# Uniting the gathered sets' sums by pairs of rounded products in place of plain fp32 ones

## The diff under test

VectorE multiplies each whole set by the row `g2`. ScalarE rounds each set's result to fp32r into `sums_hi` (in the places of three gather buffers), and VectorE subtracts that from the result and leaves the remainder, rounded, in `sums_lo`, in place of `yacc`. `sel_back` is rounded into `sel_r`. For each set and piece TensorE then makes two fp32r products, with the rounded part and with the remainder, in place of one fp32 product. `sel_r` lies behind `sel_back` in SBUF, where gates of later `v` blocks are, so the wait ahead of the load of `sel_back` is for `p0_free(144.5)`, not `p0_free(143)`: with 160 gates of 4 bytes to a block that is 108 finished `v` blocks, not 105. The store and load of `g2` follow in the same queue.

```diff
         sel_back = at("sel_back", 141.5, [SETS, P])
+        sel_r = at("sel_r", 143, [SETS, P], F32R)
+        sums_hi = [at(f"sums_hi{i}", kb, [D], F32R) for i, kb in enumerate((197.5, 205.5, 61.5))]
+        sums_lo = at("sums_lo", 173.5, [SETS, D], F32R)
...
             def row_sums(u):
 
                 for s_ in range(SETS):
-                    pe.wait_ge(s_yg, s_ + 1 if s_ < SETS - 1 else SETS + u)
-                    mm(banks(2 * u, 512), sel_back[:, s_], yacc[:, s_, quarter(u)], start=(s_ == 0), stop=False,
+                    pe.wait_ge(s_yg, SETS + s_ + 1)
+                    mm(banks(2 * u, 512), sel_r[:, s_], sums_hi[s_][:, quarter(u)], start=(s_ == 0), stop=False,
+                       skip_group_check=True)
+                    mm(banks(2 * u, 512), sel_r[:, s_], sums_lo[:, s_, quarter(u)], start=False, stop=False,
                        skip_group_check=True)
...
                 if j == 2:
                     pe.wait_ge(s_dg2, 1)
                     pe.wait_ge(s_yzero, 1)
-                    pe.wait_ge(s_selb, 16)
+                    pe.wait_ge(s_selr, 1)
...
-            act.wait_ge(s_vmm, p0_free(143))
+            act.wait_ge(s_vmm, p0_free(144.5))
             act.dma_start(sel_back[:], sel[:, 1]).then_inc(s_selb, 16)
             act.wait_ge(s_modv, 4)
             act.dma_start(gain_dram[1:2].rearrange("o (k p) -> p (o k)", p=P), modv[:, 5, :],
                           allow_slow_non_contiguous=True).then_inc(s_g2d, 16)
             act.wait_ge(s_g2d, 16)
             act.dma_start(g2row[:], gain_dram[1:2].to_broadcast([P, D])).then_inc(s_g2, 16)
+
+            act.wait_ge(s_selb, 16)
+            A(sel_r[:], sel_back[:], ACT.Copy).then_inc(s_selr, 1)
+            for s_ in range(SETS):
+                act.wait_ge(s_yg, s_ + 1)
+                A(sums_hi[s_][:], yacc[:, s_], ACT.Copy).then_inc(s_yghi, 1)
...
             dve.wait_ge(s_g2, 16)
-            for s_ in range(SETS - 1):
+            dve.wait_ge(s_used, N_TAKES)
+            for s_ in range(SETS):
                 V.tensor_tensor(yacc[:, s_], yacc[:, s_], g2row[:], ALU.mult).then_inc(s_yg, 1)
-            dve.wait_ge(s_used, N_TAKES)
-            for u in range(4):
-                V.tensor_tensor(yacc[:, SETS - 1, quarter(u)], yacc[:, SETS - 1, quarter(u)], g2row[:, quarter(u)],
-                                ALU.mult).then_inc(s_yg, 1)
+            for s_ in range(SETS):
+                dve.wait_ge(s_yghi, s_ + 1)
+                V.tensor_tensor(sums_lo[:, s_], yacc[:, s_], sums_hi[s_][:].bitcast(F32), ALU.subtract).then_inc(s_yg, 1)
```

More of the change, by code:

```diff
@@ L397, in hybrid_block @@
                                                         sem("y_low_columns_zero"), sem("g2_diagonal"), sem("y_rows_in_psum"))
-        s_sel, s_selb, s_gidxf, s_rep, s_grep, s_hrowd, s_hrep, s_yg = (
+        s_sel, s_selb, s_gidxf, s_rep, s_grep, s_hrowd, s_hrep, s_yg, s_yghi, s_selr = (
             sem("selection_loaded"), sem("selection_back_loaded"), sem("row_numbers_float"), sem("numbers_spread"),
-            sem("gates_by_row"), sem("h_rows_stored"), sem("h_rows_by_set"), sem("row_sums_times_g2"))
+            sem("gates_by_row"), sem("h_rows_stored"), sem("h_rows_by_set"), sem("row_sums_times_g2"), sem("row_sums_hi"),
+            sem("selection_rounded"))
         s_xf, s_rstd2, s_o1 = sem("x2_times_norm"), sem("last_rstd"), sem("second_rows_out")
```

## The program it belongs to

```python
def peer_ffn(h, wq, subkeys, u_tab, v_tab):
    ...
    ids = jnp.take_along_axis(cand_i, best_pos, axis=-1)
    g = jax.nn.softmax(best_s, axis=-1)
    def block(args):
        xb, idb, gb = args
        ub = jnp.take(u_tab, idb, axis=0)
        act = jax.nn.gelu(jnp.einsum('tkd,td->tk', ub, xb).astype(jnp.float32))
        vb = jnp.take(v_tab, idb, axis=0)
        return jnp.einsum('tk,tkd->td', (gb * act).astype(xb.dtype), vb)
    ...
# in reference():
        x = x + g2 * peer_ffn(h, peer_wq[l], peer_subkeys[l], peer_u[l], peer_v[l])
    return rms_norm(x, final_norm)
```

## Baseline

| | |
|---|---|
| median of 3 runs | 1893.58 us (1893.5 to 1895.4) |
| profiled execution: its own time | 1891.61 us |
| profiled execution: span of the trace | 1889.8 us |
| TensorE busy (share of the span) | 1762.6 us (93%) |
| VectorE busy | 1064.3 us (56%) |
| ScalarE busy | 259.1 us (14%) |
| chain that ended last: TensorE, DMA, VectorE | 53%, 40%, 5% |
| `row_sums` products (L808), TensorE busy | 11.0 us, 24 instructions |
| granted TensorE clock, 1820 to 1853 us | 1.00 |

### Profiler output for the unedited kernel

The page is one execution under the profiler, slowest core; times in us unless marked ns, Lnnn a source line. Parts: engine busy times, 40 slices in busy tenths (PEclk is TensorE's granted clock), DMA queues, the critical chain, the costliest instruction groups (busy, mean ns, idle before and its releaser), DMA issues.

```text
span 1889.8 us, 26620 instructions
## 1 busy us (share of the span) xinstructions
PE 1762.6 (93%) x11476; PEld 1664.3 (88%) x11476; DVE 1064.3 (56%) x1396; ACT 259.1 (14%) x487; POOL 253.5 (13%) x211
## 2 busy tenths in 40 slices
PE   8999999998999988889999999999988888899997
PEld 6888888877999988889988899999888878899996
DVE  6668574685868777774555543254445555404512
ACT  2012401535522111110000000000000000000002
POOL 0000000000000012212222132121112222202200
PEclk9999999999999999989999999999998899999999
DMA  9999897586448789989999999999999999999971
GB/s 391 422 420 416 338 308 315 204 348 254 173 162 281 265 340 339 364 342 359 422 422 422 421 420 421 381 410 421 421 421 421 421 421 421 421 377 422 420 255 45
DMA packets 95517, 672.99 MB, mean 356 GB/s; under 512 B 12608, under 2 KB 13040, under 8 KB 14816
## 3 DMA queue, kind: packets, MB, share of 16 engines
q1 hardware_dynamic: 51072, 366.46, 48.5%
q0 software_dynamic: 29040, 208.50, 27.5%
q10 hardware_dynamic: 15312, 96.68, 13.2%
HBM read 665.41 MB, written 6.18 MB: 355 GB/s over the span
## 4 chain that ended last, share of the span: by engine, by line
PE 53%; DMA 40%; DVE 5%; ACT 1%; issue 1%; SPq 0%; ACTq 0%; DVEq 0%
PE ps L511 25%; PE ps L794 17%; DMA wraw<-vtab 17%; DMA wraw<-wst 11%; DMA gat<-utab,gidx 7%; DMA mod_first<-wmod 6%; DVE gat L1527 2%; PE ps L500 1%; PE ps L501 1%; PE ps L502 1%; PE ps L650 1%; PE ps L651 1%; PE ps L652 1%; DVE mod_first L1217 1%; PE ps L808 1%
## 5 line engine op out<-in xcount | busy, mean ns | idle before, releaser
L511 PE MATMUL ps<-h,wraw 128*128 128x160 f32 (+1 forms) x4160 | 590.9, 302 | 20.6 <-DMA wraw<-wst 9.7
L511 PEld LDWEIGHTS ps<-h,wraw 128*128 128x128 f32 x4160 | 573.5, 191 | 32.1 <-ACT act_u L1063 13.8
L1538 DVE SCALAR_TENSOR_TENSOR yacc<-gat,pact,yacc 128x2048 f32<-128x2048 f32 x96 | 225.6, 2349 | 202.9 <-DMA gat<-vtab,gidx 201.5
L1527 DVE SCALAR_TENSOR_TENSOR gat<-gat,hrep 128x2048 f32<-128x2048 f32 x96 | 219.6, 2291 | 198.0 <-DMA gat<-utab,gidx 198.0
L794 PE MATMUL ps<-p,wraw 128*128 128x160 f32 x2048 | 297.5, 307 | 30.5 <-DMA wraw<-vtab 30.5
L794 PEld LDWEIGHTS ps<-p,wraw 128*128 128x128 f32 x2048 | 289.2, 196 | 38.0 <-DMA wraw<-vtab 38.0
L794 PE MATMUL ps<-p,vmore 128*128 128x160 f32 x2048 | 291.7, 304 | 18.8 <-DMA vmore<-vtab 18.8
L794 PEld LDWEIGHTS ps<-p,vmore 128*128 128x128 f32 x2048 | 284.4, 193 | 24.7 <-DMA vmore<-vtab 24.6
L1650 POOL DMA_INDIRECT gat<-vtab,gidx x96 | 137.1, 1428 | 469.6 <-DVE yacc L1538 434.7
L511 PE MATMUL ps<-hid,wraw 128*128 128x256 f32 x832 | 180.7, 379 | 0.0
L511 PEld LDWEIGHTS ps<-hid,wraw 128*128 128x128 f32 x832 | 157.9, 190 | 21.0
(11 more groups left out here) (264 smaller groups left out, 1376.6 us busy)
## 6 DMA issues: line engine op xcount, KB each, us to landing
wraw<-wst SPq DMA_DIRECT2D x131, 1024.0 KB, 10.1
wraw<-wst ACTq DMA_DIRECT2D x71, 1024.0 KB, 8.0
wraw<-vtab SPq DMA_DIRECT2D x64, 1024.0 KB, 32.8
vmore<-vtab SPq DMA_DIRECT2D x64, 1024.0 KB, 31.9
mod_ring<-wmod SPq DMA_DIRECT2D x58, 1024.0 KB, 11.0
mod_first<-wmod SPq DMA_DIRECT2D x22, 1024.0 KB, 20.0
g_ring<-wmod ACTq DMA_DIRECT2D x16, 1024.0 KB, 12.5
x<-xT SPq DMA_DIRECT2D x4, 512.0 KB, 5.5
```

What stands on the lines that cost most here:

```text
L511: r = mm(ps_w[k % 2][:, 0:T - low], wraw[:, j, kk, :], src[:, kk, low:T], start=(kk == 0), stop=(kk == KD - 1))
L1527: V.scalar_tensor_tensor(gat[slot][:], gat[slot][:], 1.0, hrep[:, s_], ALU.mult, ALU.mult, accum_out=dots[:, s_, k:k + 1]).then_inc(s_used, 1)
L1538: V.scalar_tensor_tensor(yacc[:, s_], gat[slot][:], pact[:, s_, k:k + 1], yacc[:, s_], ALU.mult, ALU.add).then_inc(s_used, 1)
```

## Measured

Run time stayed within half a per cent, down by 0.24%.

The changed kernel took 1889.9 us (median of 20 runs, 1884.5 to 1897.4) against 1895.6 us of the kernel before (20 runs, 1890.4 to 1899.7) in the same sessions: ratio 0.9976, 95% interval 0.9964 to 0.9987, 0.24% faster. The interval leaves a gain between 0.13% and 0.36%. Single executions of either kernel lie 9 to 13 us apart, so only the ratio of many runs shows a difference of 5 us.

The account below looks back on a forecast made before the run. The prediction took TensorE to bound the kernel from about 1820 us to the end. Its terms summed as 1893.6 - 4.9 (row sums) + 0.2 (stall) = 1888.9 us, with a range of 1886.9 to 1891.5 us.

Parts of the forecast that it names:

- TensorE bounds the end, so what the row sums lose comes off the time: From about 1820 us to the end, waits run through TensorE without a gap until the last piece; four pieces save 4.9 us.
- Six fp32r products take an estimated 1.34 us: Row sums of a piece on TensorE: 1.34 us at 0.22 us each, against 2.57 us in fp32, saving 1.23 us.
- The move of the wait costs 0.2 us: Store of g2 13.05 us later, last remainder at 1855.8 us, TensorE wanting it at 1854.9: stall up to 0.9, counted 0.2.
- The prediction's reason for a shorter store: Store of g2: gathers end before 1800 us, so a later store should meet less traffic and be shorter than 59 us.
- The way to slower that the prediction named: Store of g2 takes 68 us, not 59; TensorE stands some 10 us before the first piece; 1898 us; slower, chance 0.04.
- VectorE's and ScalarE's new work lies in idle time: All else new on ScalarE and VectorE costs nothing; their work behind a piece still fits beneath the next one.

## Review

### Why the prediction was right in its time, and where a term was off

The prediction was 1888.9 us, 4.7 us less than before, with a chance of 0.70 for a gain over 0.2%. Measured were 1889.9 against 1895.6 us, medians 5.7 us apart, with a ratio of 0.9976 (0.9964 to 0.9987), or 4.6 us of 1895.6. That the gain exceeds 0.2% is the likelier reading, but the interval reaches down to 0.13%. That the predicted 1888.9 lies only 1.0 us from 1889.9 is in part luck: the prediction started from a median of 3 runs, 1893.6 us, 2.0 us under that of 20, and in its saving a gain about 0.15 us too large met a cost of 0.2 us that did not appear. The main cause is the time of the row-sum products on TensorE (those with the matrix of zeros and ones, which add up the gathered tokens' sums): for each of four pieces, three fp32 products of 2.57 us in all became six fp32r products of 1.37 to 1.39 us in all (10.30 us and 5.52 us for the four pieces), and in the traces the stretch from the first of them to the end shrank from 35.8 to 31.0 us.

**TensorE bounds the end, so what the row sums lose comes off the time.** Right, and shown: with the fp32 sums made five times the traced stretch grew by 41.2 us and the measured time by 2.17% (1.99 to 2.34), 41 us. Nothing of them is hidden.

**Six fp32r products take an estimated 1.34 us.** Nearly right: 1.37 to 1.39 us. The estimate took the duration of one instruction of the output projection, 0.39 us, less the 0.16 us by which an fp32 instruction lasts longer than the interval to the next (0.59 us long, one every 0.43 us). The difference was put at 0.22 us; from 0.389, 0.592 and 2.57 / 6 us it is 0.225, so six make 1.35 us. In a long run of them that is right: with the fp32r sums made five times a further set of six took 1.36 us. The first product of a piece is 0.48 to 0.50 us long where the next ones are 0.39 to 0.40, and the set of a piece took 0.01 to 0.03 us more than a further set. The gain by the traces was so 4.75 us, not 4.9. The Trainium skill says, in "FP8 and Floating Point Precision", section "TensorE Precision Notes", that true fp32 takes four passes through the array. The trace agrees about: an fp32 product of 512 columns takes 2.57 / 3 = 0.86 us, 3.8 times the 0.226 us of an fp32r one, so two fp32r products for one fp32 product still take only 1.39 / 2.57 = 0.54 of the time.

**The move of the wait costs 0.2 us.** The forecast was that the wait for three more `v` blocks sends the store of `g2` 13.05 us later, that the store keeps its 59 us, and that TensorE stands for up to 0.9 us, of which 0.2 us was counted. The first part held: counted back from the first row sum, the store was issued 91.9 us ahead before the change and 78.9 us ahead after it. The term that was mis-sized is the store's length: it took 47.3 us. The last remainder was ready 10 us before TensorE wanted it, where the sum had it 0.9 us late, and the trace shows no stall. With only the wait moved in the kernel before, the ratio was 1.0003 (0.9984 to 1.0021), and the stretch from the first row sum was 35.8 us, as without it.

The prediction's reason for a shorter store, that the gathers end before 1800 us, was right and could have sized it. In the kernel before, from 1772 to 1782 us, the store's queue passed 289 packets, about as many as the gathers' (290) and the `v` loads' (294) queues; from 1802 to 1812 us, with the gathers over, it passed 822. A store issued later spends less of its time beside the gathers. That fits its ends, which hardly followed the first move of the issue and followed the second by a third: it was issued 92, 79 and 57 us ahead of the first row sum before the change, after it, and with the wait five blocks later still, and landed 33, 32 and 24.5 us ahead.

The way to slower that the prediction named, a store of 68 us, didn't come about; its time, by the prediction's own terms, would be 1893.6 - 4.9 + 9.9 = 1898.6 us, not 1898.

**VectorE's and ScalarE's new work lies in idle time.** Right: three copies of 1.91 us and three subtractions of together 6.68 us ended at 1850.5 us, and between the pieces, which now follow each other 1.2 us sooner, no engine but TensorE ended a wait of the chain.

**The predicted time against the spans.** The profiled execution after the change has the longer span, 1890.7 against 1889.8 us. That is no doubt on the cause: it came to the first row sum 5.65 us later, and it was 6.2 us behind already at its first `v` product, some 530 us before the first instruction that the change moves. The kernel before with nothing but the wait moved, whose work on TensorE is the same to the instruction, was 7.0 us behind there in its profiled execution, while over many runs its ratio is 1.0003. Between 600 and 800 us TensorE did 1341, 1296 and 1286 instructions in these three executions (before, after, only the wait moved), at granted clocks of 1.00, 0.97 and 0.96. Why the clock differed is not shown.

### What to carry to other kernels

Where a chain of waits runs through TensorE without a gap, price a change of number format by the interval between instructions, not by the duration of one: 512 columns took 0.43 us for each of the two instructions of an fp32 product and 0.23 us for an fp32r one, so two fp32r products for one fp32 product give back 0.40 us, as long as another engine has idle time for the rounding and the remainder. Here the rounding and the remainder ended 10 us before TensorE wanted them. When the expected gain is smaller than the spread of executions (5 us against 9 to 13 us here), compare in the traces the stretch from the first changed instruction to the end, and let a repeat of the changed work (five times) raise the effect above the spread. When a wait ahead of a transfer moves, don't shift the end of the transfer by as much: see first what other traffic it runs beside and when that ends.

### What the runs showed of the hardware

An 8 KB store of single 4-byte elements took 59.0, 47.3 and 32.6 us in the kernel before, after, and with the wait at 113 blocks. Issued 92 us ahead of the first row sum it took 59.0 us, and 55.4 us in the kernel with the fp32 sums made five times; issued 79 us ahead it took 46.5 to 47.3 us in three kernels. At 1740 to 1780 us the DMA engines of the kernel before moved 419 GB/s, and the loads of `v` were still going on when each store began. These are the packets, MB and share of 16 engines of each DMA queue in the kernel before from 1772 to 1782 us, and then from 1802 to 1812 us (q1 has the loads of `v`, q0 the gathers, q10 the store):

```profile
q1 hardware_dynamic: 294, 2.15, 50.9%
q0 software_dynamic: 290, 2.11, 50.2%
q10 hardware_dynamic: 289, 0.00, 1.6%
```

```profile
q1 hardware_dynamic: 358, 2.62, 97.0%
q10 hardware_dynamic: 822, 0.00, 4.7%
```

The Trainium skill tells in "DMA: Bandwidth & Descriptors", section "Queues, rings and completion order", that a DMA engine takes turns between its queues packet by packet. The first three rows agree with it: while all three queues had work, they passed 294, 290 and 289 packets, though one of the store's carries 4 bytes and one of the others about 7 KB. In the later rows, with the gathers over, the store passed 2.8 times as many; why it then passed more than two for each of the loads' is not shown. No run had the store alone without the loads at this place. Another 8 KB store of the same pattern, issued by GpSimd at 249 us, took 17.1 us beside other loads, and its queue shows 48 packets; what part of that is due to the fewer packets is not shown.

In the changed kernel the first fp32r product of each piece, which comes behind fp32 ones, lasts 0.50 us (0.48 in the last piece), and those behind it 0.39 to 0.40. At a granted clock of 1.00 an fp32r product of 512 columns followed the one before it every 0.226 us, and an fp32 product took 0.86 us.
